# Input RMSNorm behind the projections, in a hybrid GLA / HGRN2 step on eight cores

## The diff under test

x is multiplied by the per-feature gain alone and split; the per-token factor is put in behind the projections. x comes in over two queues, sync and ScalarE. GpSimd's constants wait for x's last piece. The squares are taken after the split, and their sums run in the middle of the second quarter on TensorE. The rank projection is multiplied by the factor before the gate's matmul. Keys of the GLA batches are multiplied by it twice (once for the keys, once for the values that meet them); HGRN keys are multiplied before the sigmoid and once after it. For the own columns the factor is the scale of the evacuation of Q, R and M. Q 0 moves from K 0's quarters to V 0's, gates and decays move a few quarters later, and K's evacuations become a stage apart from the scan of the decays. The diff is cut to its core; names of semaphores and small renamings are left out.

```diff
+GATE_AT, DECAY_AT = (2, 6), (4, 8)
...
-        own = [("Q" if kind == "K" else "R", n)] + [FILLERS[key] for key in [(kind, n)] if key in FILLERS]
+        own = [("Q", n)] if kind == "K" and n > 0 else [("R", n)] if kind == "V" else []
+        own = [("Q", 0)] * ((kind, n) == ("V", 0)) + own + [FILLERS[key] for key in [(kind, n)] if key in FILLERS]
         own = [(*item, q) for item in own for q in range(4)]
...
+    def keys_at(self, b, j):
+        return DECAY_AT[0] + 1 + j if b == 0 else self.quarters_of("K", b)[j] + 1
     def levels_at(self, b):
-        return max(self.quarters_of("K", b)[-1], self.quarters_of("Q", b)[-1] + 2) + 1
+        return max(self.keys_at(b, 3), self.quarters_of("Q", b)[-1] + 2) + 1
+    def turned_at(self, b):
+        return self.levels_at(b) + 6 + heads_of(b)
     def place(self):
-        self.at(1, "decay", 0)
-        self.at(5, "gate", 1)
-        self.at(6, "decay", 1)
+        for half in range(2):
+            self.at(GATE_AT[half], "gate", half)
+            self.at(GATE_AT[half] + 1, "log", half)
+            self.at(DECAY_AT[half], "decay", half)
         for kind, n in self.items:
             quarters = self.quarters_of(kind, n)
             e = quarters[-1]
             if kind == "K":
                 for j in range(4):
-                    self.at(max(quarters[j], 1), "keys", n, j)
-                self.at(e, "totals", n)
+                    self.at(quarters[j], "evac", n, j)
+                    self.at(self.keys_at(n, j), "keys", n, j)
+                self.at(self.keys_at(n, 3), "totals", n)
...
+        x_squares[2] = q_all[:, :, :, :].rearrange("p a b c -> p (a b c)")[:, 0:4 * T].rearrange("p (a b) -> p a b", b=T)
...
-            for c in range(4):
+            for c in (0, 2):
                 sp.dma_start(x_sb[:, 4 * c:4 * c + 4, :], x_t[:, 4 * c:4 * c + 4, :]).then_inc(x_in[c], 16)
-            sp.dma_start(rank_w, w_rank).then_inc(rank_in, 16)
...
-                if b < GLA_B:
-                    evacuated(pool, "K", b, j)
-                else:
-                    was_filled(pool, "W", last_turn_k(b - 1))
-                    me.link(pool.tensor_scalar(k[:, j, :], g_all[:, j, :], -1.0, 1.0, ALU.mult, ALU.add))
                 pool.tensor_tensor(k[:, j, 0:PRE], k[:, j, 0:PRE], suffix[:, 1:PRE + 1], ALU.mult)\
                     .then_inc(keys_made, 1)
...
+            pool.wait_ge(x_in[3], 16)
             pool.dma_start(eye[:], eye_in).then_inc(consts_in, 16)
             pool.dma_start(folds[:], fold_in).then_inc(consts_in, 16)
             pool.dma_start(sc_lv[:].rearrange("p a b -> p (a b)"), masks_in).then_inc(consts_in, 16)
...
                 pool.dma_start(wg[part_rows, :], w_gate2).then_inc(wg_in, 16)
             load_state(0)
-            for c in range(2):
-                h_rest(pool, c).then_inc(h_ready, 1)
-            for c in range(4):
-                at = slice(4 * c, 4 * c + 4)
-                h_there(pool, c)
-                pool.tensor_copy(own_h[:, at, 0:OWN], a_hi[:, at, PRE:T])
-                pool.tensor_copy(own_h[:, at, OWN:2 * OWN], a_lo[:, at, PRE:T]).then_inc(own_ready, 1)
...
+                        if i == 1 and kt == KT // 2:
+                            x_sums()
...
-            for c in range(4):
-                pe.wait_ge(x_folded, c + 1)
-                ins = small(W[:, 0:T], ones[:, 0:P], x_squares[c][:, 0, :], c == 0, c == 3)
-            ins.then_inc(x_summed, 1)
-            pe.wait_ge(rank_ready, 1)
-            last = acc[2]
-            for c in range(4):
-                h_there(pe, c)
+            def x_sums():
+                for c in range(4):
+                    pe.wait_ge(x_folded, c + 1)
+                    ins = small(W[:, 0:T], ones[:, 0:P], x_squares[c][:, 0, :], c == 0, c == 3)
+                ins.then_inc(x_summed, 1)
+            def rank_sums(c):
+                sums = acc[2][0:2 * RANK, 0:T]
+                a_there(pe, c)
...
-            pe.wait_ge(consts_in, 16 * 3)
-            gate(0)
+            pe.wait_ge(rank_ready, 1)
+            for c in range(4):
+                ins = rank_sums(c)
+            ins.then_inc(rank_done, 1)
+            pe.wait_ge(hi_made, 1)
+            for c in range(4):
+                first_hi(c)
             pe.wait_ge(lo_made, 1)
...
             ins.then_inc(mm_done, 1)
+            def own_row():
+                pe.wait_ge(own_row_made, 1)
+                small(F[0:2 * OWN, 0:1], guess_t[0:1, 0:2 * OWN], ones[0:1, 0:1]).then_inc(own_turned, 1)
...
-            def keys(i, b, j):
+            def evac(i, b, j):
+                if b >= GLA_B:
+                    return
                 act.wait_ge(mm_done, i + 1)
                 no, _ = ST.bank["K", b, j]
                 if b > 0:
                     was_filled(act, "W", last_turn_k(b - 1))
-                if b < GLA_B:
-                    act.activation(k[:, j, :], acc[no][:, 0:T], ACT.Copy).then_inc(acc_free[no], 1)
-                else:
-                    act.activation(g_all[:, j, :], acc[no][:, 0:T], ACT.Sigmoid).then_inc(acc_free[no], 1)
+                act.activation(k[:, j, :], acc[no][:, 0:T], ACT.Copy).then_inc(acc_free[no], 1)
+            def keys(b, j):
+                if b >= GLA_B:
+                    evacuated(act, "K", b, j)
+                    act.activation(g_all[:, j, :], g_all[:, j, :], ACT.Sigmoid, scale=-1.0).then_inc(sigmoid_made, 1)
...
-                scale = DKA ** -0.5 if kind == "Q" and n < GLA_B else 1.0
+                scale = 1.0
+                if kind in "QRM":
+                    act.wait_ge(own_scaled, 1)
+                    scale = own_scale[:, 1:2] if kind == "Q" and n < GLA_B else own_scale[:, 0:1]
                 act.activation(z[:], acc[bank][0:2 * OWN, :], ACT.Copy, scale=scale).then_inc(acc_free[bank], 1)
...
+            for c in (1, 3):
+                act.dma_start(x_sb[:, 4 * c:4 * c + 4, :], x_t[:, 4 * c:4 * c + 4, :]).then_inc(x_in[c], 16)
+            act.dma_start(rank_w, w_rank).then_inc(rank_in, 16)
             act.wait_ge(zeroed, 1)
             me.link(act.activation(z[:, 0:1], ones[0:2 * OWN, 0:1], ACT.Sqrt))
+            def a_high(c):
+                act.wait_ge(x_in[c], 16)
+                for t in range(4 * c, 4 * c + 4):
+                    ins = act.activation(a_hi[:, t, :], x_sb[:, t, :], ACT.Copy, scale=vec[:, V_MIX + t:V_MIX + t + 1])
+                ins.then_inc(a_hi_made, 1)
+            def x_square(c):
+                act.activation(x_squares[c], x_sb[:, 4 * c:4 * c + 4, :], ACT.Square).then_inc(x_sq, 1)
+            act.wait_ge(vec_in, 16)
             for c in range(4):
-                act.wait_ge(x_in[c], 16)
-                act.activation(x_squares[c], x_sb[:, 4 * c:4 * c + 4, :], ACT.Square).then_inc(x_sq, 1)
+                a_high(c)
             act.wait_ge(rank_in, 16)
             act.activation(rank_hi, rank_w, ACT.Copy).then_inc(rank_hi_made, 1)
+            split(0)
+            x_square(0)
+            split(1)
+            x_square(1)
+            x_square(2)
+            x_square(3)
+            split(2)
             act.wait_ge(mean_made, 1)
             inverse_root(norm_t, guess_t)
-            split(0)
-            for c in range(4):
-                at = slice(4 * c, 4 * c + 4)
-                act.wait_ge(h_made, c + 1)
-                act.activation(a_hi[:, at, :], x_sb[:, at, :], ACT.Copy).then_inc(h_hi, 1)
-            for i in range(1, AHEAD + 1):
-                split(i)
-            act.wait_ge(rank_done, 1)
-            act.activation(gr, acc[2][0:2 * RANK, 0:T], ACT.Copy).then_inc(acc_free[2], 1)
-            gate(0)
+            split(3)
+            def own_parts():
+                act.activation(own_h[:, :, 0:OWN], a_hi[:, :, PRE:T].bitcast(F32), ACT.Copy)
+                act.activation(own_h[:, :, OWN:2 * OWN], a_lo[:, :, PRE:T].bitcast(F32), ACT.Copy)\
+                   .then_inc(own_ready, 1)
             for i in range(ST.n + 3):
                 ahead = 0 < i < ST.n - AHEAD
                 if ahead and i < ST.own_alone:
...
                     name, n = stage[0], stage[1]
                     if name == "gate":
                         gate(n)
+                        if n == 0:
+                            own_parts()
                     elif name == "decay":
                         decay(n)
+                    elif name == "evac":
+                        evac(i, n, stage[2])
...
+            def evac(i, b, j):
+                if b < GLA_B:
+                    return
+                dve.wait_ge(mm_done, i + 1)
+                was_filled(dve, "W", last_turn_k(b - 1))
+                no, _ = ST.bank["K", b, j]
+                dve.tensor_tensor(g_all[:, j, :], acc[no][:, 0:T], rstd_neg[:], ALU.mult).then_inc(acc_free[no], 1)
             def keys(b, j):
                 if b < GLA_B:
                     dve.wait_ge(g_made, b + 1)
                     g = g_all[:, 4 * b + j, :]
+                    evacuated(dve, "K", b, j)
```

(111 more changed lines are left out.)

7 lines of the change are left out of this document (3 added, 4 removed).

## The computation

```python
h = _rmsnorm(x, norm_mix)                 # x * rsqrt(mean(x*x) + EPS) * g
proj = h @ w_in                           # D = 2048 -> q, k, v, gr, r, f, i, m ...
log_ga = log_sigmoid(gr_a @ w_gate2 + b_gate2) / GLA_GATE_NORM
o_a, s_a = gated_linear_attention(qa, ka, va, log_ga, s_gla)
f = lb + (1.0 - lb) * sigmoid(f_b)
o_b, s_b = gated_linear_attention(silu(q_b), 1.0 - f, i_b, log(f), s_hg)
o_a = _rmsnorm(o_a, gla_norm) * silu(r_a)
o_b = _rmsnorm(o_b, hg_norm) * silu(r_b)
x = x + (sigmoid(m_a) * (o_a @ w_branch_a) + sigmoid(m_b) * (o_b @ w_branch_b)) @ w_out
hid = square(relu(_rmsnorm(x, norm_mlp) @ w_up))
x = x + hid @ w_down
y = _rmsnorm(x, norm_final)
```

## Where the time went without the edit

| | before |
|---|---|
| time, median of 3 runs | 1205.05 us (1201.46 to 1205.12) |
| profiled execution, span of its slowest core | 1213.6 us |
| spans of the eight cores | 1202.6 to 1213.6 us |
| TensorE busy | 1041.7 us, 86% |
| DVE busy | 895.0 us, 74% |
| ScalarE busy | 757.4 us, 62% |
| GpSimd busy | 141.5 us, 12% |
| moved by DMA | 349.23 MB, mean 288 GB/s |

### Profiler output for the unedited kernel

One profiled execution on the slowest core, in us unless ns is written; L12 is line 12 of the kernel. 1 busy time (PEld: TensorE's weight loads), 2 busy tenths in 40 slices (PEclk: granted clock), 3 DMA queues, 4 the chain that ended last, 5 costly groups with the idle time before them and its releaser, 6 DMA issues.

```text
span 1213.6 us, 15537 instructions; the slowest of 8 cores (1202.6 to 1213.6 us)
## 1 busy us (share of the span) xinstructions
PE 1041.7 (86%) x6200; PEld 787.0 (65%) x6200; DVE 895.0 (74%) x867; ACT 757.4 (62%) x715; POOL 141.5 (12%) x170
## 2 busy tenths in 40 slices
PE   1899999999999998999999987687777777676776
PEld 0788787887788886888888855364444444344443
DVE  4787475855679588679679687787877778777776
ACT  3786565656665655665666566676666666656564
POOL 1651001210021121122112100000000000000000
PEclk9999999999999999999999999899999999988989
DMA  8489787977889888888888989999999999999995
GB/s 241 143 274 323 232 274 247 289 252 247 271 274 290 274 267 281 275 284 279 274 261 276 312 274 318 331 335 331 321 330 335 332 328 317 331 325 325 329 328 181
DMA packets 52023, 349.23 MB, mean 288 GB/s; under 512 B 6114, under 2 KB 6515, under 8 KB 11504
## 3 DMA queue, kind: packets, MB, share of 16 engines
q1 hardware_dynamic: 48960, 338.24, 86.2%
q0 software_dynamic: 2992, 10.01, 2.4%
HBM read 341.61 MB, written 6.62 MB: 287 GB/s over the span
## 4 chain that ended last, share of the span: by engine, by line
PE 45%; DMA 25%; DVE 15%; ACT 8%; issue 4%; POOL 3%; SPq 0%; DVEq 0%; ACTq 0%
DMA raw<-weights 24%; DVE w_lo L1078 11%; ACT w_hi L869 7%; PE acc L647 7%; PE acc L670 7%; PE acc L648 7%; PE acc L649 6%; PE acc L671 6%; PE outs L627 4%; PE scored L627 3%; PE sums L627 2%; DMA work<-x_t 1%; POOL tots L564 1%; POOL k L551 1%; POOL a_parts L416 1%
## 5 line engine op out<-in xcount | busy, mean ns | idle before, releaser
L1078 DVE TENSOR_TENSOR w_lo<-raw,w_hi 128x2048 fp32r<-128x2048 f32 x316 | 730.6, 2316 | 217.3 <-ACT w_hi L869 214.9
L869 ACT ACTIVATE w_hi<-raw 128x2048 fp32r<-128x2048 f32 x316 | 602.3, 1911 | 183.2 <-DMA raw<-weights 161.8
L647 PE MATMUL acc<-a_parts,w_hi 128*128 128x264 f32 x880 | 253.1, 288 | 5.9 <-DVE w_lo L1078 5.9
L648 PE MATMUL acc<-a_parts,w_hi 128*128 128x264 f32 x880 | 249.5, 284 | 0.0
L649 PE MATMUL acc<-a_parts,w_lo 128*128 128x264 f32 x880 | 249.1, 283 | 0.0
L670 PE MATMUL acc<-w_hi,own_h 128*80 128x512 f32 x416 | 170.0, 409 | 12.7 <-DVE w_lo L1078 10.8
L670 PE MATMUL acc<-w_hi,own_a 128*80 128x512 f32 x320 | 133.7, 418 | 50.0 <-DVE w_lo L1078 47.2
L647 PEld LDWEIGHTS acc<-a_parts,w_hi 128*128 128x128 f32 x880 | 165.8, 188 | 13.9 <-DVE w_lo L1078 8.2
L648 PEld LDWEIGHTS acc<-a_parts,w_hi 128*128 128x128 f32 x880 | 165.9, 189 | 0.8
L671 PE MATMUL acc<-w_lo,own_h 128*80 128x512 f32 x416 | 165.4, 398 | 0.0
L649 PEld LDWEIGHTS acc<-a_parts,w_lo 128*128 128x128 f32 x880 | 165.1, 188 | 0.0
(11 more groups left out here) (213 smaller groups left out, 982.9 us busy)
## 6 DMA issues: line engine op xcount, KB each, us to landing
raw<-weights SPq DMA_DIRECT2D x316, 1024.0 KB, 8.0
raw<-weights SPq DMA_DIRECT2D x12, 256.0 KB, 7.8
work<-x_t SPq DMA_DIRECT2D x4, 528.0 KB, 10.9
st<-state_gla POOLq DMA_DIRECT2D x4, 512.0 KB, 9.6
gla_prompt<-ps POOLq DMA_DIRECT2D x8, 256.0 KB, 4.8
gla_sample<-st POOLq DMA_DIRECT2D x4, 512.0 KB, 4.2
st<-state_hgrn POOLq DMA_DIRECT2D x4, 256.0 KB, 5.8
hgrn_prompt<-ps POOLq DMA_DIRECT2D x4, 256.0 KB, 7.0
```

What stands on the lines that cost most here:

```text
L647: pe.matmul(sums, hi[:, cols], a_hi[:, kt, :], start=kt == 0, stop=False)
L648: pe.matmul(sums, hi[:, cols], a_lo[:, kt, :], start=False, stop=False)
L869: act.activation(w_hi[:, i % PART_N, :], raw_of(i), ACT.Copy).then_inc(hi_made, 1)
L1078: dve.tensor_tensor(w_lo[:, i % PART_N, :], raw_of(i), w_hi[:, i % PART_N, :].bitcast(F32), ALU.subtract).then_inc(lo_made, 1)
```

## On the chip

The kernel now needs 0.54% more time.

The kernel became slower: 1211.6 us against 1204.7 us (medians of six runs each, side by side), a ratio of 1.0054 with a 95% interval of 1.0040 to 1.0067. One of the six runs of the changed kernel took 1260.1 us, with a lower granted clock on one half of the chip; such slow runs, which every kernel here can have, are in no ratio.

The account below looks back on a forecast made before the run. The prediction took TensorE to bound the first 700 us, so its earlier start would move the end: 1205 - 17 (earlier start) + 5 (new tile order and ScalarE's gate) = 1193 us, range 1186 to 1202.

Parts of the forecast that it names:

- TensorE's start: At the kernel's start, x and the rank weights are split without waiting for the norm: TensorE starts near 18, 17 us earlier.
- the sums' cost: Under the first two weight tiles, the four sums of squares cost TensorE about 0.6 us each.
- what moves its dense start moves the end: First 700 us: TensorE is the bound with hardly a gap from 35.12 us, so its 17 us earlier start shortens the kernel.
- The charge of 5 us for the new order of tiles and ScalarE's gate: Early stretch: reordered tiles with busy DVE, and ScalarE's gate (near 8 us) ahead of an evacuation, give back 5 us together.
- mostly in DVE's slack: HGRN keys: two more DVE operations, 14 us over 400, were to fall mostly in time DVE has free.
- the rival that each added DVE operation holds TensorE: Whole kernel: every added DVE operation holds TensorE, 21 us against 17 gained, giving 1209 us; slower had chance 0.04.
- The stretch between: Quarters 20 to 165: no term in the sum; the HGRN keys' added DVE operations were taken as mostly in slack.
- the stream of weights follows on unchanged: Beyond 700 us: the weight stream continues as before, with no term in the sum.

## Afterwards

### Why the prediction was wrong

**The main cause.** TensorE did begin 16 us earlier, and had nothing of it left by the end of quarter 20, the 21st weight tile (131.9 us, against 130.8 before). What feeds it was near its limit already in the kernel before, one engine after the other: ScalarE, which splits each weight tile and works off both gates in one queue (14.38 and 14.51 of 15 us in 50 to 80 us), then DVE (14.40 in 80 to 95), then DMA (a share of 1.01 in 95 to 110). With the gates' exponential and logarithm left out, and four of five table loads with them, ScalarE had less to do, and quarter 20 ended 5.2 us sooner in the changed kernel, at 126.7 us, but only 0.4 us sooner in the kernel before; with only half of each of the tiles 6 to 20 loaded as well the changed kernel's ended another 2.4 us sooner. So relieving the supply gave back 7.6 us, under half of what was lost; the rest is counted in the traces below, and no run took it away. Nor did the time come out ahead: with the exponential and logarithm left out of both kernels, the changed one took 0.3% more. From quarter 20 to 165 the changed kernel then loses 4 us more; quarter 165 ends 5.0 us later than in the kernel before, and the time is 6.5 us longer (1.0054).

**TensorE's start: held.** The forecast was near 18 us, 17 us earlier; it was 19.28, 15.8 us earlier. x was in by 11.15 us, when GpSimd, which waits for its last piece, issued the first constants; 12.5 had been the estimate. Some of it was only moved work: the sums of squares (1.79 us) and the first gate's matmuls (near 2 us) stood in TensorE's wait, or ahead of quarter 0's end, and now stand behind it. The prediction named the sums' cost and left it out of its sum.

**The step that failed: "what moves its dense start moves the end".** From a TensorE that is full, its longest sum of waits 5.9 us in 600 (8.9 in all), the prediction took it for the sole limit. A full engine shows that its suppliers keep up with it; it doesn't show that they could do it 16 us sooner. In the kernel before ScalarE was busy 14.38 of 15 us in 50 to 65 us beside a TensorE at 15.00. The gate, which needs the norm, began at 45.89 us where it had begun at 46.10. The head start at quarter 0 (17.5 us by the median of the cores) went like this up to quarter 20, on the mean of the eight cores: TensorE paused 9.2 us more; it ran at half clock more often, which cost 4.4 us; and the moved work came to 3.8 us, less 0.8 us that now lies behind quarter 20. Together 16.6, of the 17.3 us by which the way from quarter 0 to 20 grew (100.7 against 83.4 us). What remains is smaller gaps between matmuls.

The Trainium skill, Perfetto Trace Analysis, section Identifying the Most-Contended Engine, warns that the busy share of matmuls isn't a good measure of how near TensorE is to roofline. No run here measures that distance; what the full busy share hid here was how little reserve its suppliers had. The same page's section Optimization Strategy holds that a kernel can have several regimes with different most-contended engines. The traces agree: without the gates' two operations ScalarE fell from 14.64 to 12.52 of 15 us in 50 to 65 us, and DVE stood at 14.46 of 15 in the window behind it, 65 to 80 us.

**The charge of 5 us for the new order of tiles and ScalarE's gate: mis-sized.** The order alone, put into the kernel before, cost 15 us (quarter 20 at 145.7 us, ratio 1.0133): three own tiles behind each V quarter follow each other on one accumulator, and their evacuation queues behind splits. Yet in the changed kernel neither the Q, R and M tiles in blocks between the first V quarters (1.0036) nor Q 0 back among the first K quarters (1.0035) kept the head start; quarter 20 ended at 129.9 and 131.4 us. With the blocks the waits changed their names, from the accumulator (8.1 us) to split weights (5.6 us) with 12.6 us of waiting for DMA behind them, and stayed. So the order and the supply are limits that lie side by side, and taking away one bares the next.

**DVE's added work, "mostly in DVE's slack": held, roughly.** Without the factor in keys and values the time was no shorter (1.0066), and quarter 20 came 1.4 us sooner, at 130.5 us. The run isn't clean, as GpSimd took over part of that work, at a cost that wasn't measured apart. But it doesn't support the rival that each added DVE operation holds TensorE, which named 1209 us: that this lies near the measured time is luck.

**The stretch between, put at nothing: 5 us.** The sum had no term for the way from quarter 20 to 165, beyond DVE operations in DVE's slack. TensorE needed 588.7 us there instead of 583.6: on the mean of the cores 3.5 us more of pauses, and 1.9 us that more half clock cost. Two pauses recur with the last HGRN batches: 2.44 us ahead of a K quarter where it was 1.78, and a new one of 1.22 us ahead of the scores. Without the factor in keys and values the first was back at 1.78 us in the last two batches, so the longer way of the HGRN keys over DVE does reach TensorE there, by 0.7 us a batch, though the pauses of the whole stretch were no shorter; the second stayed, and its likely cause is that keys and levels now come a quarter later, which wasn't tried. Behind quarter 165, where "the stream of weights follows on unchanged", the timed 6.5 us leave 1.5 us, within what one trace can tell.

**What stays open.** Without the gates' two operations and with half the load 4.1 us of pauses and 8.5 us at half clock were left before quarter 20, with DVE at 14.46 of 15 us in 65 to 80 us; DVE was not relieved by itself, half the load was not tried in the kernel before, and the pauses in front of quarter 20 stood at the shared accumulator of the own tiles (3.5 us). And a lead at quarter 20 did not reach quarter 165 whole: the 5.2 us that quarter 20 had gained over the changed kernel without the gates' two operations were 0.3 there, the 7.6 us with half the load as well were 4.4. The timed ratios (1.0017 and 1.0005 against 1.0054) say 4.5 and 5.9 us at the end. For the first that is nearer to the whole lead than to what its trace has left at quarter 165, but each trace is one execution, good to a microsecond or two, and 1.7 us of such a gain the kernel before shows as well (0.9986).

### What to carry to other kernels

A full engine isn't a sole limit: before counting an earlier start as gained, add up for the same stretch what each supplier has to do, and see whether its queue, too, begins earlier. Look for work that waits for the late value (here the gate, which needs the norm) and stands ahead of tile splits in the same in-order queue: leaving out a part of it gave 5.2 us at quarter 20. Where several limits lie within a few per cent of each other, an idle time taken from one of them returns as another wait, and each pause can cost clock on top.

### What the runs showed of the hardware

In all these traces, eight cores at work, the granted clock of TensorE was recorded as 1.0 or 0.5 (2.4 or 1.2 GHz), never between. In the changed kernel it fell to half near 82 and 124 us on all cores and near 103 us on four, and near 55 us on two, for 3.4 us at a time or twice that, and near 260 and 472 us on most. On the profiled slowest core: the falls at 81.7 and 102.2 us come at the end of, or just behind, pauses of 5.3 us (76.98 to 82.27) and 3.6 us (98.02 to 101.59), and that at 474 us behind one of 2.44 us; but in front of those at 126 and 263 us stands no pause over 0.6 us. In the kernel before, two cores show two falls ahead of quarter 20 and four others one between quarters 20 and 165. Both kernels also start slowly: on the profiled cores matmuls of 264 columns begin 0.22 us apart up to 23.7 us (40.5 us before) and 0.12 us apart from there. The clock's records begin at that time, so the 1.00 of the stretch 0 to 20 us doesn't show it.

ScalarE loads tables between the gates' functions, 1.28 us each, five times in 45 to 80 us in both kernels: in the changed one ahead of the first gate's exponential (49.00 us) and logarithm (51.67), of the decay's exponential (59.48), and again of the second gate's logarithm (70.27) and the decay's exponential (76.27). The Trainium skill, ScalarE: Activation LUTs, section What ACT_TABLE_LOAD costs, gives 1283 ns for a load, and the trace agrees; its section Table sets names a set with both functions, by which one load would do for the pair. The traces show a load at every change between the two, and the measurement decides.
